# Attention by chunks of three query tiles, with whole output-product halves inside the attention loop

### What does this kernel compute?

```python
def _diff_attention(q, k, v, lam, lam_init, subln_g):
    ...
        p = jax.nn.softmax(s, axis=-1)
        a = p[:, :, 0] - lam * p[:, :, 1]
        return jnp.einsum('bhqk,bhkd->bhqd', a.astype(v.dtype), v)
    ...
    o = _rms(o, subln_g) * (1.0 - lam_init)
...
        attn = _diff_attention(q, k, v, lam, lam_init, subln_g[l])
        pool = _pool_mixer(p, pool_w[l], pool_scale[l])
        mix = jnp.concatenate([attn, pool], axis=-1)
        h = h + jnp.einsum('blm,md->bld', mix, w_out[l])
        h = h + _expert_choice_ffn(_rms(h, ln2_g[l]), w_router[l], w_gate[l], w_up[l], w_down[l])
```

### What does the change do?

The loop goes by chunks of three query tiles: trio j is chunk j // 4, head j % 4, so each chunk's four heads are done after 12 steps. Queries and keys of a trio are loaded for each trio (12 loads, the keys of a head three times). The norm of the attention output of a trio (square, mean, root, reciprocal, scale) is made in the loop, one trio behind. Output half-tiles of the first six tiles are made whole (8 row blocks) in 12 turns of the loop, and added to x on VectorE straight from PSUM; nothing goes through memory. The last three tiles are made whole after the loop, among the transposes and router products of the first six. The first three value products are queued among the last transposes of x.

```diff
--- before.py
+++ after.py
...
-
-
-        half_turns = {s: n for n, s in enumerate([s for s in range(3, TURNS) if s % 3 < 2][:2 * NT])}
+        PER = 3 * HEADS
+        LAST = NT - 3
+
+
+        def tile_of(s):
+            return 3 * (s // PER) + s % 3
+
+        def rows_of(s):
+            return ROWS[tile_of(s)]
+
+
+        out_turns = dict(zip((18, 19, 21, 22, 24, 25, 30, 31, 33, 34, 36, 37), range(2 * LAST)))
+        mean_turns = {3 * j + 6: j for j in range(TRIOS - 1)}
+        scale_turns = {3 * j + 7: j for j in range(TRIOS - 1)}
...
-            if s in half_turns:
-                b7_use["half", half_turns[s]] = len(b7_use)
+            for kind, turns in (("mean", mean_turns), ("out", out_turns)):
+                if s in turns:
+                    b7_use[kind, turns[s]] = len(b7_use)
             if s % 3 == 1 and s >= 4:
                 b7_use["pv", (s - 4) // 3] = len(b7_use)
-        assert len(b7_use) == TRIOS + 2 * NT
-
-
-
-
-        early_subln = {STEPS: (0, 1), STEPS + 1: (2, 3), STEPS + 2: (4, 5)}
-        LATE = 7
-
-        def o_bank(j):
-            return j % 6 if j < LATE else 7
+        b7_use["mean", TRIOS - 1] = len(b7_use)
...
+            def load_x(t):
+
+                if t == 0:
+                    sp.dma_start(h2[0][0:META, :], meta_tokens).then_inc(s_hx[0], 16)
+                    sp.dma_start(h2[0][META:P, :], x[0, 0:P - META, :]).then_inc(s_hx[0], 16)
+                else:
+                    a = P * t - META
+                    sp.dma_start(h2[t][0:ROWS[t], :], x[0, a:a + ROWS[t], :]).then_inc(s_hx[t], 16)
+
+            def store_h2(t):
+
+                skip = META if t == 0 else 0
+                h2_done(sp, t)
+                sp.dma_start(out[0, P * t + skip - META:P * t + ROWS[t] - META, :], h2[t][skip:ROWS[t], :]
+                             ).then_inc(s_res, 16)
+
...
             sp.wait_ge(proj_done, ITEMS)
-            sp.wait_ge(s_stk[0], 16 * 6)
             load_w_out(0)
+            load_w_out(1)
+            load_x(0)
+            load_x(1)
             sp.wait_ge(pool_done, 3 * GROUPS)
-            load_w_out(1)
-            for n in range(2 * NT):
-                t, half = n // 2, n % 2
-                sp.wait_ge(b7_taken, b7_use["half", n] + 1)
-                sp.dma_start(sums[P * t:P * t + ROWS[t], 512 * half:512 * half + 512], out_half[0:ROWS[t], :]
-                             ).then_inc(s_half, 16)
-
+            for t in range(2, LAST):
+                load_x(t)
...
+            def load_trio(j):
+
                 for half in range(2):
-                    load_q(h, 0, half)
-                    load_q(h, 1, half)
-                    load_k(h, half)
+                    load_q(j, 0, half)
+                    load_q(j, 1, half)
+                    load_k(j, half)
...
             pool.wait_ge(proj_done, ITEMS)
-            load_heads(1)
-            pool.wait_ge(scores, 2 * NT)
-            load_heads(2)
-            pool.wait_ge(scores, 4 * NT)
-            load_heads(3)
+            wait_parts(HEADS - 1)
+            load_trio(1)
+            for j in range(2, TRIOS):
+                pool.wait_ge(scores, 6 * (j - 1))
+                load_trio(j)
...
-                n = t - (NT - 4)
+                n = t - (NT - 5)
                 if 0 <= n < 4:
                     act.wait_ge(s_wv, 16)
                     act.activation(w_v_hi[:, 2 * n:2 * n + 2, :], w_v[:, 2 * n:2 * n + 2, :], ACT.Copy).then_inc(wv_hi, 1)
...
             def take_pv(j):
-                h, at = j // 3, 3 * P * (j % 3)
-                N = sum(ROWS[3 * (j % 3):3 * (j % 3) + 3])
+                c, h = j // HEADS, j % HEADS
+                N = CHUNK3[c][1]
                 act.wait_ge(pv_third, 3 * j + 3)
-                act.activation(mixT[:, h, at:at + N], PS[:, 7, 0:N], ACT.Copy).then_inc(b7_taken, 1)
+                if c == 2:
+                    act.wait_ge(half_done, 6)
+                act.activation(mix_att[c % 2][:, h, 0:N], PS[:, 7, 0:N], ACT.Copy).then_inc(b7_taken, 1)
 
             def take_pool(n):
                 g, c = n // 3, n % 3
                 act.wait_ge(pool_done, n + 1)
-                act.activation(mixT[:, HEADS + g, OFF[c]:OFF[c] + WID[c]], PS[:, 6 + n % 2, 0:WID[c]], ACT.Identity,
+                act.activation(mix_pool[:, g, OFF[c]:OFF[c] + WID[c]], PS[:, 6 + n % 2, 0:WID[c]], ACT.Identity,
                                scale=psc[:, g:g + 1]).then_inc(pool_taken, 1)
 
-            def take_half(n):
-                R = ROWS[n // 2]
-                act.wait_ge(half_done, n + 1)
-                if n:
-                    act.wait_ge(s_half, 16 * n)
-                act.activation(out_half[0:R, :], PS[0:R, 7, :], ACT.Copy).then_inc(b7_taken, 1)
-
-
             def square_o(j):
-                at, W = CHUNK3[j // HEADS]
-                if j >= 2:
-                    act.wait_ge(oms, j - 1)
-                act.activation(o_sq[j % 2][:, 0:W], mixT[:, j % HEADS, at:at + W], ACT.Square).then_inc(osq, 1)
+                c, h = j // HEADS, j % HEADS
+                W = CHUNK3[c][1]
+                act.wait_ge(b7_taken, b7_use["pv", j] + 1)
+                if j:
+                    act.wait_ge(oms, j)
+                act.activation(o_sq[:, 0:W], mix_att[c % 2][:, h, 0:W], ACT.Square).then_inc(osq, 1)
+
+            def take_mean(j):
+                W = CHUNK3[j // HEADS][1]
+                act.wait_ge(oms, j + 1)
+                if j:
+                    act.wait_ge(o_ready, j)
+                act.activation(o_rt[:, 0:W], PS[:, 7, 0:W], ACT.Copy).then_inc(b7_taken, 1)
 
             def root_o(j):
                 W = CHUNK3[j // HEADS][1]
-                act.wait_ge(oms, j + 1)
-                if j >= 2:
-                    act.wait_ge(o_ready, j - 1)
-                act.activation(o_rt[j % 2][:, 0:W], PS[:, o_bank(j), 0:W], ACT.Sqrt, bias=eps[:, 0:1]).then_inc(ort, 1)
+                act.wait_ge(b7_taken, b7_use["mean", j] + 1)
+                act.activation(o_rt[:, 0:W], o_rt[:, 0:W], ACT.Sqrt, bias=eps[:, 0:1]).then_inc(ort, 1)
+
+            def square_h2(t):
+                R = ROWS[t]
+                h2_done(act, t)
+                if t == 0:
+                    act.wait_ge(scores, 2 * STEPS)
+                else:
+                    act.wait_ge(ssq2, t)
+                act.activation(h2_sq[0:R, :], h2[t][0:R, :], ACT.Square, accum_out=st2[0:R, 0, t:t + 1]).then_inc(ssq2, 1)
+
+            def root_h2(a, b):
+                R = ROWS[a]
+                act.wait_ge(var2, 1 if a == 0 else a - LAST + 2)
+                act.activation(st2[0:R, 2, a:b], st2[0:R, 1, a:b], ACT.Sqrt).then_inc(std2, 1)
...
             def scale_o(j):
-                at, W = CHUNK3[j // HEADS]
-                o = mixT[:, j % HEADS, at:at + W]
+                c, h = j // HEADS, j % HEADS
+                W = CHUNK3[c][1]
+                o = mix_att[c % 2][:, h, 0:W]
                 dve.wait_ge(ort, j + 1)
-                link(dve.reciprocal(o_rt[j % 2][:, 0:W], o_rt[j % 2][:, 0:W]))
-                dve.scalar_tensor_tensor(out=o, in0=o, scalar=sg[:, 1:2], in1=o_rt[j % 2][:, 0:W],
+                link(dve.reciprocal(o_rt[:, 0:W], o_rt[:, 0:W]))
+                dve.scalar_tensor_tensor(out=o, in0=o, scalar=sg[:, 1:2], in1=o_rt[:, 0:W],
                                          op0=ALU.mult, op1=ALU.mult).then_inc(o_ready, 1)
+
+            def add_half(n):
+
+                t, half = n // 2, n % 2
+                rows = h2[t][:, 512 * half:512 * half + 512]
+                dve.wait_ge(half_done, n + 1)
+                if half == 0:
+                    dve.wait_ge(s_hx[t], 32 if t == 0 else 16)
+                dve.tensor_tensor(rows, PS[:, 7, :], rows, ALU.add).then_inc(b7_taken, 1)
 
             for s in range(TURNS):
...
-                scale_o(j)
-
-
+                if s in scale_turns:
+                    scale_o(scale_turns[s])
+                if s in out_turns:
+                    add_half(out_turns[s])
+
+
+            scale_o(TRIOS - 1)
             dve.memset(lgT[:, L:NT * P], 0.0).then_inc(pad_set, 1)
+
+            def var_h2(a, b):
...
+            for t in range(LAST):
+                norm_h2(t)
+                if t == 1:
+                    add_att(LAST)
+                if t == 2:
+                    var_h2(LAST, LAST + 1)
+                if t == 3:
+                    add_att(LAST + 1)
+                if t == 4:
+                    var_h2(LAST + 1, LAST + 2)
+            add_att(LAST + 2)
+            var_h2(LAST + 2, LAST + 3)
+            for t in range(LAST, NT):
+                recip_h2(t, t + 1)
+                norm_h2(t)
 
 
...
+                if t >= 6:
+                    v_item(t - 6)
+            for t in range(NT - 6, NT):
+                v_item(t)
 
...
-                        ins = pe.matmul(PS[0:R, 3 * m + c, 0:CHW], stk[b][:, m, n, P * q:P * q + R],
-                                        stk[b][:, m, 2, CHS * c:CHS * c + CHW], start=n == 0, stop=n == 1)
```

(224 more changed lines are left out.)

155 lines of the change are left out of this document (45 added, 110 removed).

### What did one profiled run look like?

The page is one execution under the profiler, slowest core; times in us unless marked ns, Lnnn a source line. Parts: engine busy times, 40 slices in busy tenths (PEclk is TensorE's granted clock), DMA queues, the critical chain, the costliest instruction groups (busy, mean ns, idle before and its releaser), DMA issues.

```text
span 1946.3 us, 38019 instructions
## 1 busy us (share of the span) xinstructions
PE 1776.2 (91%) x15796; PEld 1613.0 (83%) x15796; DVE 1543.2 (79%) x1583; ACT 1314.6 (68%) x1736; POOL 976.3 (50%) x579
## 2 busy tenths in 40 slices
PE   4999878999779619999999999999999999999996
PEld 3798755777645319999999999999999999999995
DVE  5128996888875488888888888889889899888883
ACT  5126656777633307778878878878878778788783
POOL 1045560000002107959568578577587586595581
PEclk9999989999979859999999999999999999999998
DMA  6022266440136409999999999999999999999993
GB/s 200 1 66 66 88 142 158 94 88 23 45 107 208 177 26 320 334 335 328 366 347 366 346 347 351 366 346 368 352 339 368 353 338 373 351 336 376 340 342 79
DMA packets 243226, 484.39 MB, mean 249 GB/s; under 512 B 9296, under 2 KB 28496, under 8 KB 242928
## 3 DMA queue, kind: packets, MB, share of 16 engines
q1 hardware_dynamic: 233968, 452.15, 65.3%
q0 software_dynamic: 9088, 29.83, 7.1%
HBM read 452.19 MB, written 29.75 MB: 248 GB/s over the span
## 4 chain that ended last, share of the span: by engine, by line
PE 63%; DVE 11%; POOL 10%; issue 8%; ACT 6%; DMA 2%; SPq 0%; DVEq 0%; ACTq 0%; POOLq 0%
PE PS L1707 14%; PE PS L1698 14%; PE PS L1701 7%; PE PS L1704 7%; POOL a_bf L681 4%; POOL act_f L680 3%; PE PS L1621 3%; PE PS L1464 3%; PE PS L1449 3%; PE PS L1540 3%; POOL a_hl L688 2%; PE PS L1488 2%; DVE tmp_r L1142 2%; PE PS L1520 2%; ACT w_hi L936 2%
## 5 line engine op out<-in xcount | busy, mean ns | idle before, releaser
L1328 DVE TENSOR_TENSOR w_lo<-raw,w_hi 128x2048 bf16<-128x2048 f32 x384 | 926.8, 2415 | 139.2 <-ACT w_hi L936 132.9
L936 ACT ACTIVATE w_hi<-raw 128x2048 fp32r<-128x2048 f32 x384 | 733.1, 1911 | 39.3 <-PE PS L1707 37.3
L680 POOL TENSOR_TENSOR act_f<-silu,up_s 128x260 f32<-128x260 f32 x128 | 204.2, 1596 | 299.0 <-issue 287.4
L1707 PE MATMUL PS<-x_hl,w_hi 128*128 128x260 f32 x2048 | 308.6, 292 | 0.0
L688 POOL TENSOR_TENSOR a_hl<-act_f,a_hl 128x260 fp32r<-128x260 f32 x128 | 287.0, 2257 | 26.4 <-ACT a_hl L959 26.4
L1698 PE MATMUL PS<-x_hl,w_hi 128*128 128x260 f32 x2048 | 291.0, 284 | 2.7 <-DVE x_hl L1364 1.2
L1698 PEld LDWEIGHTS PS<-x_hl,w_hi 128*128 128x128 f32 x2048 | 263.7, 189 | 3.9 <-DVE w_lo L1328 1.8
L1707 PEld LDWEIGHTS PS<-x_hl,w_hi 128*128 128x128 f32 x2048 | 259.9, 189 | 0.0
L681 POOL TENSOR_TENSOR a_bf<-silu,up_s 128x260 bf16<-128x260 f32 x128 | 230.7, 1803 | 0.0
L945 ACT ACTIVATE low_sum<-PS 128x260 f32<-128x260 f32 x320 | 122.9, 384 | 124.2 <-PE PS L1707 123.9
L1701 PE MATMUL PS<-x_bf,w_lo 128*128 128x130 bf16 x2048 | 164.4, 222 | 0.0
(11 more groups left out here) (198 smaller groups left out, 3076.2 us busy)
## 6 DMA issues: line engine op xcount, KB each, us to landing
raw<-in_w_gate SPq DMA_DIRECT2D x64, 2048.0 KB, 11.4
raw<-in_w_up SPq DMA_DIRECT2D x64, 2048.0 KB, 9.9
raw<-in_w_down SPq DMA_DIRECT2D x64, 2048.0 KB, 9.1
stk<-parts POOLq DMA_DIRECT2D x24, 520.0 KB, 9.4
w_raw<-in_w_in SPq DMA_DIRECT2D x12, 512.0 KB, 4.4
parts<-stage SPq DMA_DIRECT2D x16, 346.0 KB, 3.0
w_out_r<-in_w_out SPq DMA_DIRECT2D x2, 2048.0 KB, 19.7
sums<-out_half SPq DMA_DIRECT2D x16, 256.0 KB, 2.0
```

What stands on the lines that cost most here:

```text
L680: pool.tensor_tensor(act_f[u][:], gate[:], up_s[u][:], ALU.mult).then_inc(a_mul, 1)
L936: act.activation(w_hi[n % CUT][:], raw[g % RAW][:, :, 256 * u:256 * u + 256], ACT.Copy).then_inc(hi_ready, 1)
L1328: dve.tensor_tensor(w_lo[n % CUT][:], raw[g % RAW][:, :, 256 * u:256 * u + 256], w_hi[n % CUT][:].bitcast(F32), ALU.subtract).then_inc(lo_ ...
L1707: ins = pe.matmul(PS[:, b + 1, 0:2 * CAP], hi[:, k, two], of_hl[:, k, :], start=False, stop=ends and k == KD - 1, skip_group_check=True)
```

### How long did it take before?

| | |
|---|---|
| median of 3 runs | 1945.91 us (1945.31 to 1947.82) |
| the profiled execution | 1948.15 us, span 1946.3 us |
| mean granted TensorE clock | 0.964 |
| busy: PE, DVE, ACT, POOL | 91%, 79%, 68%, 50% |
| transposes of x end and the value products begin | 42.5 us |
| one scaling of an attention output on DVE (L1205) | 0.62 us |
| attention loop | about 298 to 557 us |
| first output product of the tail | 569.7 us |
| last residual sum of the tail | 659.3 us |

### Faster or slower?

Slower: a run takes 2.4% more time than it did.

The kernel after takes 1993.09 us (1990.92 to 1993.33, 4 runs) against 1946.24 us before (median of 4 runs): ratio 1.0237, 95% interval 1.022 to 1.0255, so 47 us slower. The profiled execution has a span of 1991.4 us, against 1946.3 us.

What follows compares the result with a forecast made beforehand. The prediction took TensorE to bound most of the attention loop and VectorE's chain the rest. Its terms, +60 us in the loop, -28 in the tail and -5 for earlier value products, gave +27: 1972 us, range 1946 to 1992.

Steps and rivals of the forecast that it cites:

- TensorE's work is only moved: In the attention loop and tail: TensorE's work stays the same and changes place; the whole change costs +27 us.
- the end of the loop: Trio 11, which held no products before, gets two whole halves; TensorE needs 29 us instead of 21, 8 more.
- the tail: After the loop: 24 row-block products fewer, 21 us, and no wait for its first tile's issue and norm; -28 us.
- The trios without products win nothing and get 3.2 us longer by the reciprocal and the scaling: +19.: Trios 1 to 5 and 9: held by VectorE's chain, which gets a 2.56 us reciprocal and 0.62 us scaling; +19 us.
- a trio takes 21 us with or without products: Attention loop before: late steps without products take about as long as those with them, so 21 us either way.
- Trios with two whole halves get 8 us longer, because they are bound by TensorE: +41 for five.: Trios 6 to 8, 10 and 11: TensorE's added products cost about 8 us each, +41 us together.
- The value products begin among the transposes: -5.: Before the loop: value products start among the transposes instead of at 42.5 us, an estimated -5 us.
- The strongest way to the other side: Loop and tail: reciprocal fits VectorE's idle time, product-free steps drop to 6.3 us, tail norms hide; 1938 us, faster 0.13.

### Why was the prediction wrong?

The prediction was 1972 us, with a range of 1946 to 1992; the kernel took 1993.09 us. The direction was right, the size was 27 us instead of 47. Its reason for it, that TensorE's work is only moved, out of turns in which it cost nothing and into turns in which it costs, while the norm goes onto VectorE's chain, is what the runs show. What failed are the last two terms of its sum, the end of the loop (+8 us, measured +15.9) and the tail (-28 us, measured -17.9); the trios ahead of them came out right in sum only, as errors of either sign cancelled.

**The main cause** is where the output products lie in the loop. The kernel before had four row blocks of the output product in each of 18 turns, and they were free: with three of every four cut to 16 columns the kernel took the same time (ratio 1.0007, 0.9995 to 1.0019), as a path through VectorE and ScalarE of the same length stood beside TensorE's. The change goes by chunks and wants whole halves, which exist only once a chunk's four heads are normed, so the early turns have no products and twelve later ones have eight row blocks each. With seven of the eight cut to 16 columns, the new kernel took 1968.6 us, 25 us less. And with all of its matmuls kept, but those for the pooled half of the last three tiles moved from the tail back into early turns, it took 1970.9 us: 22 of the 47 us are back by this alone. TensorE ran about 1620 matmuls in both kernels between the loop's first maximum and the logits. Before, that stretch was 380.0 us with 340.2 busy; after, 431.3 us with 357.1 busy. So of 51 us more, 34 are idle time of TensorE and 17 are more busy time for as many matmuls, at a mean granted clock of 0.93 instead of 0.95.

**The second cause** is the norm of the attention output inside the loop. Its root needs another function table than the exponentials, and its reciprocal takes 2.54 us of VectorE. In a trio without products they stand on the chain of waits (kernel after, trio 3: start us, us, what):

```profile
359.80 1.28 ACT L849
...
361.12 0.59 ACT o_rt L849
...
362.11 1.28 ACT L797
...
367.58 0.56 DVE aT_lo L1198
368.13 2.47 DVE o_rt L1207
370.61 0.02 issue
370.63 0.62 DVE mix_att L1208
371.25 1.16 DVE mx L1158
```

L849 is the root with its table load ahead of it, L797 the load back for the exponentials, L1207 the reciprocal, and the next maximum (L1158) waits behind the scaling. Without the reciprocals and with a copy for the root the kernel took 1977.0 us, 16 us less by the medians and 21 by the ratios to the kernel before on the same chip; without the reciprocals alone 1985.4 us, 8 to 11 less. Six pieces back in the early turns and the norm's reciprocals and table loads gone, both together, gave 1958.4 us, ratio 1.0046. 9 to 12 us remain that no run took apart. The Trainium skill, page "ScalarE activation tables: per-element evaluation and per-set limits", section "What a function is on this engine", says that two functions in different sets are one table load of 1283 ns apart; the trace agrees, with 1283 ns as the mean of the loads at L849 and of those at L797.

Point by point:

- *The trios without products win nothing and get 3.2 us longer by the reciprocal and the scaling: +19.* Trios 2 to 5 went from about 21 to 23.8 us, +2.8 each, trio 9 +2.4, and trio 1, which was at 23.4 before, +0.4. The sum of the six is 14.1. The size was near, the mechanism incomplete: with the reciprocal taken out trios 1 to 5 stayed at 23.3 to 24.0 us and trio 9 at 22.5, and only with the table loads gone too did five of them come to between 20.3 and 22.9, trio 1 to 24.8. The prediction counted no table load. It also read that a trio takes 21 us with or without products; trio 10 of the kernel before, which had none, took 22.7 us at a granted clock of 0.85, where trios 4 and 7, of the same tiles and with products, took 21.1 at 1.00.
- *Trios with two whole halves get 8 us longer, because they are bound by TensorE: +41 for five.* Trios 6 to 8 got 10.2 longer each, trio 10 6.6. TensorE's busy time in such a trio rose by the 8 us of the sum (28.8 us of 31.2, for 20.7 of 21.0), but it isn't the only bound: with seven of eight row blocks cut, trios 6 to 8 still took 27.9 us, 4.1 more than a trio without products. On the chain, with the products cut or not, stands the wait for PSUM bank 7, which the halves share with the product with the values; no run gave the halves a bank of their own, so what the sharing costs isn't shown. In the kernel after the chain in trio 6 is:

```profile
444.85 2.47 DVE o_rt L1207
447.32 0.03 issue
447.35 0.62 DVE mix_att L1208
447.97 0.61 DVE h L1218
448.58 0.04 issue
448.62 1.83 PE PS L1562 x9
```

  The product with the values (L1562) waits for the addition of the half (L1218), and that for the reciprocal ahead of it in the same queue.
- *The value products begin among the transposes: -5.* They start at 36.3 us, and the loop's first maximum came 4.7 us earlier. Right. The terms up to the start of trio 11, this one, +19 and four of the five +8, make +47; it starts 48.6 us later (571.1 for 522.5). That the sum held up to there is in part luck: trios 6 to 8 were put 7 us too low, and trio 0, 1.8 us longer, at nothing, while the trios without products were put 5 us and trio 10 1.4 us too high.
- *The tail: -28.* This is the step that failed, together with the +8 us of trio 11 ahead of it. It spoke of ten whole halves in the loop, and the change has twelve: the last two stand in turns 36 and 37, after the last scores, where PE has nothing else to overlap them with. The chain of the kernel after there:

```profile
603.27 6.07 PE PS L1580 x8
609.35 0.33 PE PS L1545 x3
609.67 3.45 PE PS L1580 x8
...
613.89 2.84 PE PS L1580 x6
616.73 0.29 PE PS L1545 x3
617.02 2.77 PE PS L1580 x6
```

  These four pieces, 28 of the 32 matmuls of the last two halves, are 15.1 us of output products, the first at a granted clock of 0.58 (6.07 us for eight matmuls), the next at 1.00 (3.45 for eight). Trio 11 and the drain took 63.1 us instead of 47.2, +15.9, where the sum had +8. The tail itself got 17.9 us shorter and not 28. It does have 48 row-block products instead of 72, but it now ends with the last three tiles, whose norm, transposes and router product have no output product left to hide behind:

```profile
694.87 1.76 PE PS L1664 x16
...
696.83 1.14 ACT h_sq L858 x2
...
698.24 1.29 DVE hn L1266
699.58 1.11 PE PS L1654 x8
700.71 1.03 ACT hnT L910
701.78 3.60 PE PS L1664 x16
```

  Square, norm, transposes (L1654), their copy (L910) and the router product (L1664) come one after the other, the first router product at a granted clock of 0.50 and twice as slow as the one at 694.87 us (3.60 for 1.76 us), until 712.1 us. From the last router product at full clock that is 15.5 us; before, the last residual sum began at 659.3 us and the logits were transposed at 665.5. So +8 and +10 us were missing in these two terms, which is most of the 20 us that the sum was short.
- *The strongest way to the other side: the reciprocal fits into VectorE's idle time.* It doesn't: in a trio without products VectorE still is idle 3.1 us (20.6 of 23.7 busy), but the reciprocal stands in its queue just where the next maximum is due (L1207 and L1158 above).
- The reloads of keys, which the prediction didn't price, cost nothing: with keys loaded for the first two trios only, the kernel took 1996.3 us (ratio 1.0248, 1.0231 to 1.0265). The reloads of queries weren't tried alone.

### What carries over to other kernels?

Where one engine's spare work fills gaps in a chain of other engines, its price depends on how evenly it lies, not on its sum: four row blocks in each of 18 turns were free, and of eight in each of 12 later turns seven cost 25 us. The Trainium skill, page "Perfetto Trace Analysis", section "Optimization Strategy", says that interleaving regimes that differ in their most contended engine may improve performance; the return of six pieces to the early turns, -22 us, is a case of it. Before work is moved from a tail into a loop, count every piece of it, those in the drain too, and look at what hid behind it in the tail: the last steps there become serial once it is gone.

A busy share near 100%, and even a chain of waits that runs through an engine, doesn't say that less work on it makes the kernel faster: TensorE was busy 20.8 of 21.1 us in a trio before, the chain ran through its output products, and three quarters of them cut to 16 columns changed nothing, since a second path of the same length took over.

### What did the hardware show beyond what was expected?

- The granted clock followed the missing products. In turns where PE had only transposes to make between waits it was at the lower of its two levels (1.2 of 2.4 GHz) in some stretches, 0.50 in this one of the kernel after, and the 12 matmuls of scores behind them (at 366.2 us) took 3.66 us, where the 12 of the next scores (at 375.7 us), at 1.00, took 2.30:

```profile
364.40:368.60 4.20, 2.96 (x11) 2.95 (x12) 2.89 (x4) 3.14 (x7) 0.00 (x0) 0.50 0.00 0
```

  Six pieces of four row blocks put into early turns brought the clock of trio 4 from 0.86 to 1.00, so that eight matmuls more cost 1.8 us of busy time. The Trainium skill, page "TensorE: Matmul & The Clock Gate", section "What's actually happening", calls the throttled state the default that activity releases; the trace agrees, 0.86 without the products and 1.00 with them.
- Taking 2.5 us off VectorE in a trio without products gave back 0.7 us or less: the next engine on the chain, itself slowed by the idle time, was just behind. What share of the 47 us the clock alone has wasn't measured apart.
